# Latent attention: heads in pairs, and no queries, gates or outputs for the meta tokens

**Trace summary.** The page is one execution under the profiler, slowest core; times in us unless marked ns, Lnnn a source line. Parts: engine busy times, 40 slices in busy tenths (PEclk is TensorE's granted clock), DMA queues, the critical chain, the costliest instruction groups (busy, mean ns, idle before and its releaser), DMA issues.

```text
span 1640.2 us, 26894 instructions
## 1 busy us (share of the span) xinstructions
PE 1575.4 (96%) x10602; PEld 1353.2 (83%) x10602; DVE 963.0 (59%) x1884; ACT 818.2 (50%) x2034; POOL 87.5 (5%) x43
## 2 busy tenths in 40 slices
PE   7999899999999998998999999999999899999997
PEld 6698778887899998887888988898888765878775
DVE  3277396455178865887777777777762125565401
ACT  3264444454167764565666666666652125444410
POOL 1143000000000000000000000000000001212100
PEclk9999999999999999999999999999999999999989
DMA  9354132122445555131111011111102523232210
GB/s 357 149 201 155 65 103 99 55 75 78 154 172 188 180 180 180 52 129 52 52 48 57 27 53 53 53 53 52 52 27 85 198 103 129 78 104 78 78 52 26
DMA packets 26157, 167.36 MB, mean 102 GB/s; under 512 B 3632, under 2 KB 6064, under 8 KB 6448
## 3 DMA queue, kind: packets, MB, share of 16 engines
q1 hardware_dynamic: 24848, 164.53, 28.8%
q10 hardware_dynamic: 1184, 1.11, 0.2%
HBM read 164.58 MB, written 1.05 MB: 101 GB/s over the span
## 4 chain that ended last, share of the span: by engine, by line
PE 86%; DVE 5%; ACT 4%; DMA 2%; issue 2%; SPq 0%; DVEq 0%; ACTq 0%
PE bank L700 9%; PE bank L716 8%; PE bank L717 7%; PE bank L718 7%; PE bank L1068 4%; PE bank L1051 4%; PE bank L856 3%; PE bank L802 3%; PE bank L1218 3%; PE bank L730 3%; PE bank L1202 3%; PE bank L1081 3%; PE bank L1053 2%; PE bank L1052 2%; DMA ring<-wstream 2%
## 5 line engine op out<-in xcount | busy, mean ns | idle before, releaser
L632 DVE TENSOR_TENSOR w_lo<-ring,w_hi 128x1024 fp32r<-128x1024 f32 x96 | 121.6, 1269 | 111.9 <-ACT w_hi L1398 111.3
L1398 ACT ACTIVATE w_hi<-ring 128x1024 fp32r<-128x1024 f32 x130 | 136.9, 1056 | 56.2 <-PE bank L718 49.3
L700 PE MATMUL bank<-arena,ring 128*128 128x256 f32 (+1 forms) x624 | 142.8, 389 | 1.2 <-DVE arena L2223 0.6
L632 POOL TENSOR_TENSOR w_lo<-ring,w_hi 128x1024 fp32r<-128x1024 f32 x34 | 85.9, 2526 | 974.0 <-ACT w_hi L1398 974.0
L700 PEld LDWEIGHTS bank<-arena,ring 128*128 128x128 f32 x624 | 119.4, 192 | 22.3 <-DVE arena L2223 1.0
L1366 ACT ACTIVATE arena<-bank 128x272 f32<-128x272 f32 (+3 forms) x165 | 67.1, 408 | 140.4 <-PE bank L718 47.7
L1051 PE MATMUL bank<-x_hi,w_hi_rw 128*128 128x272 f32 x384 | 135.1, 352 | 0.1
L716 PE MATMUL bank<-u_hi,w_hi 128*128 128x256 f32 (+1 forms) x448 | 127.8, 285 | 1.7 <-DVE w_lo L632 1.4
L718 PE MATMUL bank<-u_hi,w_lo 128*128 128x256 f32 (+1 forms) x448 | 127.7, 285 | 0.0
L717 PE MATMUL bank<-u_lo,w_hi 128*128 128x256 f32 (+1 forms) x448 | 127.4, 284 | 0.0
L1053 PE MATMUL bank<-x_hi,ring_lo 128*128 128x272 f32 x384 | 110.8, 289 | 0.0
(11 more groups left out here) (455 smaller groups left out, 4079.0 us busy)
## 6 DMA issues: line engine op xcount, KB each, us to landing
ring<-wstream SPq DMA_DIRECT2D x151, 1024.0 KB, 4.9
con<-consts SPq DMA_DIRECT2D x1, 2520.0 KB, 15.2
h<-xT SPq DMA_DIRECT2D x1, 1024.0 KB, 5.9
arena<-wlora ACTq DMA_DIRECT2D x1, 1024.0 KB, 4.9
outT<-h SPq DMA_DIRECT2D x2, 512.0 KB, 2.9
arena<-decays SPq DMA_DIRECT2D x2, 384.0 KB, 5.5
arena<-decays SPq DMA_DIRECT2D x1, 256.0 KB, 5.7
vec<-vecs SPq DMA_DIRECT2D x1, 252.5 KB, 5.7
```

Of the source, the lines that this page charges most:

```text
L632: ops.tensor_tensor(lo, whole, hi.bitcast(F32), ALU.subtract).then_inc(S(signal), 1)
L700: ins = nc.tensor.matmul(b[:, 0:T], weights(), rhs(k), start=k == 0, stop=k == kt - 1)
L1398: nc.scalar.activation(hi, whole, ACT.Copy).then_inc(S("w_hi_ready"), 1)
```

**Starting point.**

| What | Before |
|---|---|
| median of three runs | 1643.56 us |
| the profiled execution | 1641.98 us, span 1640.2 us |
| TensorE matmul busy | 1575.4 us, 96% |
| VectorE, ScalarE, GpSimd busy | 963.0, 818.2, 87.5 us |
| mean granted TensorE clock | 0.987 |
| granted clock from 1560 to 1580 us, and from 1580 to 1600 us | 0.81, 1.00 |
| first projection of the heads starts | 1371.51 us |
| output product starts | 1564.36 us |
| 1400 to 1420 us: TensorE, VectorE, ScalarE busy | 20.00, 10.12, 9.19 us |
| gate projection of one head, 24 products, starts | 1501.61 to 1504.51 us |
| output product, 256 records of 128x272 (two for each product) | 61.3 us busy |

**Task.**

```python
def _causal_block_attention(q_nope, q_rope, k_nope, k_rope, v):
    L = q_nope.shape[1]                       # 272 = 16 + 256
    scale = (QK_NOPE + QK_ROPE) ** -0.5       # 128 and 64
    bounds = [(0, N_META)] + [(s, min(s + Q_BLOCK, L)) for s in range(N_META, L, Q_BLOCK)]
    outs = []
    for s, e in bounds:
        sc = (jnp.einsum('bqhd,bkhd->bhqk', q_nope[:, s:e], k_nope[:, :e])
              + jnp.einsum('bqhr,bkr->bhqk', q_rope[:, s:e], k_rope[:, :e])).astype(jnp.float32) * scale
        mask = jnp.arange(s, e)[:, None] >= jnp.arange(e)[None, :]
        p = jax.nn.softmax(jnp.where(mask, sc, neg), axis=-1).astype(v.dtype)
        outs.append(jnp.einsum('bhqk,bkhd->bqhd', p, v[:, :e]))
    return jnp.concatenate(outs, axis=1)

def _mla_mixer(x, pos, ...):                  # 16 heads
    h = x @ w_in
    c_q, c_kv, k_rope, g = jnp.split(h, [512, 768, 832], axis=-1)
    q = (_rms_norm(c_q, q_norm) @ w_q_up).reshape(B, L, H, 192)
    q_nope, q_rope = q[..., :128], _rope(q[..., 128:], pos)
    kv = (_rms_norm(c_kv, kv_norm) @ w_kv_up).reshape(B, L, H, 256)
    k_nope, v = kv[..., :128], kv[..., 128:]
    k_rope = _rope(k_rope, pos)
    o = _causal_block_attention(q_nope, q_rope, k_nope, k_rope, v).reshape(B, L, 2048)
    return (o * jax.nn.silu(g)) @ w_out

# second_block: h = h + _rms_norm(m, norm_post[i]) after each layer; return h[:, N_META:]
```

**Modification.** Heads go two at a time. Scores of both heads of a pair are made in one block, first the plain product of each, then the rotary products side by side (head a from partitions 0 to 63, head b from 64 to 127), each head in a bank of its own. Queries, gates, attention outputs and the output product cover the 256 input tokens only; keys and values still cover 272. The meta keys stand in front of each query block, so a head has 144 and 272 score columns, and values are padded with zeros to 128 meta rows. A gate projection now stands between the scores and the first transposes. The order of the weights and of the splits follows.

```diff
+SCORES = META + CH + T2
...
-                project_tokens(lambda k: ckvn[:, k, :], 2, [(0, P), (P, P), (2 * P, META)])
+                project_tokens(lambda k: ckvn[:, k, :], 2, RCH)
...
-    for h in range(AH):
-        if h % 2 == 0:
-            order += [("mla_w_q_up_2", k * P, [(h * 192 + 128, 64), (h * 192 + 320, 64)]) for k in range(4)]
-        order += [("mla_w_q_up_2", k * P, [(h * 192, P)]) for k in range(4)]
-        order += [("mla_w_kv_up_2", k * P, [(h * 256, P)]) for k in range(2)]
+
+    def queries_keys(h):
+        r = [("mla_w_q_up_2", k * P, [(h * 192 + 128, 64), (h * 192 + 320, 64)]) for k in range(4)]
+        for i in (h, h + 1):
+            r += [("mla_w_q_up_2", k * P, [(i * 192, P)]) for k in range(4)]
+            r += [("mla_w_kv_up_2", k * P, [(i * 256, P)]) for k in range(2)]
+        return r
+
+    order += queries_keys(0)
+    for h in range(0, AH, 2):
         order += outs("mla_w_in_2", MLA_G, [h], DT)
+        if h + 2 < AH:
+            order += queries_keys(h + 2)
+        order += outs("mla_w_in_2", MLA_G, [h + 1], DT)
     order += outs("mla_w_out_2", 0, range(8), IT)
...
-            def project_q(hd):
-                if hd % 2 == 0:
-                    project_split(cqn_hi, cqn_lo, 4, T=T2)
-                    raw = pn[0]
-                project_split(cqn_hi, cqn_lo, 4, T=T2)
-                if hd % 2 == 0:
-
-                    pe.wait_ge(S("proj_taken"), raw)
-                    nc.tensor.matmul(bank[2][:, 0:T2], C("perm"), qr[:, (hd // 2) % 2, 0, :], start=True, stop=True)\
-                        .then_inc(S("qr_swapped"), 1)
-
-            def project_k(hd):
+            q_hi, q_lo = cqn_hi, cqn_lo
+
+            def project_rope_q(pair):
+
+                project_split(q_hi, q_lo, 4)
+                raw = pn[0]
+                project_split(q_hi, q_lo, 4)
+                return raw
+
+            def swap_q(pair, raw):
+                pe.wait_ge(S("proj_taken"), raw)
+                nc.tensor.matmul(bank[2][:, 0:T1], C("perm"), qr[:, pair % 2, 0, :], start=True, stop=True)\
+                    .then_inc(S("qr_swapped"), 1)
+
+            def project_k_q_k(pair):
                 project_split(ckvn_hi, ckvn_lo, 2, T=T2)
-                in_ready[hd] = pn[0]
-
-            def scores(hd):
-                q, k = hin[:, hd % 2, 0, :], hin[:, hd % 2, 1, :]
-                r = slice(64 * (hd % 2), 64 * (hd % 2) + 64)
-                qrot, krot = qr[r, (hd // 2) % 2, 2, :], kr[r, 1, :]
-                pe.wait_ge(S("proj_taken"), in_ready[hd])
-                pe.wait_ge(S("qr_ready"), hd // 2 + 1)
-                if hd >= 1:
-                    pe.wait_ge(S("at_masked"), hd)
-                for o, q0, nq, nk in ((bank[3][:, 0:128], 0, P, 128), (bank[3][:, 128:384], P, P, 256), (bank[4][0:META, 0:T2], 2 * P, META, T2)):
-                    nc.tensor.matmul(o, q[:, q0:q0 + nq], k[:, 0:nk], start=True, stop=False)
-                    ins = nc.tensor.matmul(o, qrot[:, q0:q0 + nq], krot[:, 0:nk], start=False, stop=True)
-                ins.then_inc(S("at_scores"), 1)
+                project_split(q_hi, q_lo, 4)
+                project_split(ckvn_hi, ckvn_lo, 2, T=T2)
+                in_ready[pair] = pn[0]
+
+            def project_gate():
+                project_split(u2_hi, u2_lo, DT)
+
+            def scores(pair):
+                pe.wait_ge(S("proj_taken"), in_ready[pair])
+                pe.wait_ge(S("qr_ready"), pair + 1)
+                if pair >= 1:
+                    pe.wait_ge(S("at_masked"), 2 * pair)
+                first, second = (0, 0, META + CH), (META + CH, P, T2)
+
+                def plain(j, at, q0, nk, **kw):
+
+                    return nc.tensor.matmul(bank[3 + j][:, at:at + nk], hin[:, j, 0, q0:q0 + P], hin[:, j, 1, 0:nk], **kw)
+
+                def rotary(j, at, q0, nk, **kw):
+
+                    r = slice(64 * j, 64 * j + 64)
+                    return nc.tensor.matmul(bank[3 + j][:, at:at + nk], qr[r, pair % 2, 2, q0:q0 + P], kr[r, 1, 0:nk], **kw)
+
+                for j in range(2):
+                    plain(j, *first, start=True, stop=False)
+                for j in range(2):
+                    rotary(j, *first, start=False, stop=True)
+                for j in range(2):
+                    rotary(j, *second, start=True, stop=False)
+                for j in range(2):
+                    plain(j, *second, start=False, stop=True).then_inc(S("at_scores"), 1)
 
             def transpose_probs(hd):
-                pb = hd % 2
+                p = pr[:, hd % 2, :]
                 pe.wait_ge(S("at_probs"), hd + 1)
                 if hd >= 1:
                     pe.wait_ge(S("at_pT_taken"), hd)
-                for o, src, n in ((bank[6][:, 0:128], pr[:, pb, 0:128], P), (bank[6][:, 128:256], pr[:, pb, 128:256], P),
-                                  (bank[6][:, 256:272], pr2[0:META, pb, 0:128], META),
-                                  (bank[6][:, 272:400], pr[:, pb, 256:384], P), (bank[6][:, 400:416], pr2[0:META, pb, 128:256], META),
-                                  (bank[6][0:META, 416:432], pr2[0:META, pb, 256:272], META)):
-                    ins = nc.tensor.transpose(o, src, C("ident", n, n))
+
+                for o, at in ((bank[6][:, 0:P], META), (bank[6][:, P:2 * P], 2 * META + CH), (bank[6][:, 2 * P:3 * P], SCORES - P),
+                              (bank[5][:, 0:P], 0), (bank[5][:, P:2 * P], META + CH)):
+                    ins = nc.tensor.transpose(o, p[:, at:at + P], C("ident"))
                 ins.then_inc(S("at_pT"), 1)
 
             def values(hd):
@@ -1319,31 +1344,38 @@
                 if hd >= 1:
                     pe.wait_ge(S("at_o_taken"), hd)
                 v = slice(hd * P, (hd + 1) * P)
-                nc.tensor.matmul(bank[7][:, 0:T2], vt[:, 0, v], pT[:, pb, 0:T2], start=True, stop=False)
-                nc.tensor.matmul(bank[7][:, P:T2], vt[:, 1, v], pT[:, pb, 272:416], start=False, stop=False)
-                nc.tensor.matmul(bank[7][:, 2 * P:T2], vt[0:META, 2, v], pT[0:META, pb, 416:432], start=False, stop=True)\
+                nc.tensor.matmul(bank[7][:, 0:T1], vt[:, 1, v], pT[:, pb, 0:T1], start=True, stop=False)
+                nc.tensor.matmul(bank[7][:, P:T1], vt[:, 2, v], pT[:, pb, T1:3 * P], start=False, stop=False)
+                nc.tensor.matmul(bank[7][:, 0:T1], vt[:, 0, v], pT[:, pb, 3 * P:], start=False, stop=True)\
                     .then_inc(S("at_o"), 1)
...
-            pe.wait_ge(S("mla_lo"), 2 + DT + 4)
-            project_q(0)
-            project_k(0)
-            project_split(u2_hi, u2_lo, DT, T=T2)
+            pe.wait_ge(S("mla_lo"), 2 + 4)
+            raw = project_rope_q(0)
+            project_k_q_k(0)
+            swap_q(0, raw)
             pe.wait_ge(S("kr_ready"), 1)
-            for hd in range(AH):
-                scores(hd)
-                if hd >= 1:
-                    transpose_probs(hd - 1)
-                if hd + 1 < AH:
-                    project_q(hd + 1)
-                if hd >= 1:
-                    values(hd - 1)
-                if hd + 1 < AH:
-                    project_k(hd + 1)
-                    project_split(u2_hi, u2_lo, DT, T=T2)
-            transpose_probs(AH - 1)
-            values(AH - 1)
+            pe.wait_ge(S("mla_lo"), 2 + 4 + DT)
+            for pair in range(AH // 2):
+                a, b = 2 * pair, 2 * pair + 1
+                more = pair + 1 < AH // 2
+                scores(pair)
+                project_gate()
+                transpose_probs(a)
+                if more:
+                    raw = project_rope_q(pair + 1)
+                else:
+                    project_gate()
+                values(a)
+                if more:
+                    swap_q(pair + 1, raw)
+                transpose_probs(b)
+                if more:
+                    project_k_q_k(pair + 1)
+                values(b)
+                if more:
+                    project_gate()
             pe.wait_ge(S("at_o_taken"), AH)
-            project_and_sum(lambda k: om[:, k, :], IT, T2)
+            project_and_sum(lambda k: om[:, k, :], IT, T1)
...
+            def exponential(hd):
+                pb = hd % 2
+                act.wait_ge(S("at_max"), hd + 1)
+                for i, cut in enumerate((slice(0, META + CH), slice(META + CH, SCORES))):
+                    ins = nc.scalar.activation(pr[:, pb, cut], pr[:, pb, cut], ACT.Exp, scale=SCALE_A, bias=nm[:, pb, 2 + i:3 + i],
+                                               accum_out=nm[:, pb, 4 + i:5 + i])
+                ins.then_inc(S("at_exp"), 1)
...
-            take_q(0)
-            take_k_gate(0)
-            for hd in range(AH):
-                pb = hd % 2
-                if hd >= 1:
-                    take_pT(hd - 1)
-                if hd + 1 < AH:
-                    take_q(hd + 1)
-                act.wait_ge(S("at_max"), hd + 1)
```

(217 more changed lines are left out.)

**Predicted.** TensorE was taken to bound the attention stage; 25 us from eight pairs, less 7 of waits, plus 4, 3.5 and 3.5 at the end, gave near 29 us, a few more with rotary overlap: 1612 us, range 1602 to 1622.

**Outcome.** The kernel now needs 2.8% less time.

The changed kernel takes 1596.93 us, the median of four runs (1595.18 to 1597.54), beside 1643.38 us for the kernel before in the same series: a ratio of 0.9717, 95% interval 0.9701 to 0.9734. The profiled execution took 1597.16 us, with a span of 1595.4 us.

What follows compares the result with a forecast made beforehand.

Steps and rivals of the forecast that it cites:

- That TensorE bounds the attention: From first projection to output product TensorE is full, so TensorE time removed is time saved while the softmax stays hidden.
- The price of two heads' scores in the new order: Attention scores: 3.6 us for two heads in place of 6.2, with 3.2 for products and about 0.4 for changes.
- a few more: Scores: unsized extra gain beyond the near 29 us sum if the two heads' rotary products overlap.
- The 144-column product: Scores: four products of 144 columns per pair of heads, each 0.34 us from start to start.
- The two changes between 128 and 64 rows: Scores: contraction rows change twice for two heads, not ten times, costing about 0.4 us together.
- The transposes: Transposes of the probabilities: five even ones save 0.25 us a pair.
- The values: Value products of the heads: cost 0.2 us more a pair.
- The projections: Projections in the attention: shorter ones save 0.5 us a pair, by proportion.
- the wait behind the gate: Transposes come after only one gate projection (2.9 us), so TensorE waits 0.6 us a pair for the softmax.
- The start: Start of the attention heads: a wait of 2 us, part of the 7 us that come back.
- The end: End of attention: last heads' waits shrink about 4 us, steadier clock saves 3 to 4, output product 3.5.
- The way to a slower kernel: Both heads' softmax chain exposed in every pair, some 4 us wait against 3.2 saved, clock falling: 1650 us; slower 0.03.

**Why the prediction was right on the direction and wrong on the size.**

The forecast was 1612 us, with a range of 1602 to 1622; the kernel went from 1643.4 to 1596.9 us. The main cause of the gain is TensorE time of the attention scores: they fell from 49.7 to 18.5 us over the 16 heads, 31.2 of the 46.5 us gained (1.6 less if a tail is counted with them that the trace books late: in the new kernel the projection behind the scores starts 0.03 us after their last record, and its first product takes 0.2 us longer than its successors).

**That TensorE bounds the attention, so that its time counts in full: right.** With the score products of the 16 meta queries dropped from 15 heads of the old kernel, and nothing else, the kernel was 17.7 us shorter; those products had taken 1.12 us a head, 16.8 us in all.

**The price of two heads' scores in the new order: right in its mechanism, mis-sized at 3.6 us for a pair; it measured 2.3.** This is the term that failed most, by 1.3 us a pair or some 10 us in all (0.2 us a pair of this is the late booked tail). Three things were in it, two of them wrong:

- The forecast took the two heads' 64-row rotary products one after another, and left their overlap to "a few more". They do overlap: the four take 0.90 us. With both heads' products put on the same 64 partitions they took 1.60 us, and the kernel 1603.6 us. That is 0.7 us a pair, 5.6 us; the rest of that kernel's 6.7 us fits a lower granted clock in its first pair (0.83 from 1380 to 1400 us, 1.00 in the changed kernel).
- The 144-column product was priced at 0.34 us, from the distance to a neighbour of 16 rows in the old kernel. That distance held a change of shape. In the new kernel the records of plain products of 144 columns, two for each product, start 0.12 us apart, so a product is 0.24 us (two take 0.59, 0.1 of it the change behind them): 0.1 less for each of four, 0.4 us a pair.
- The two changes between 128 and 64 rows were put at 0.4 us together. That was right: in the trace the record ahead of each change and the one behind it take about 0.1 us more each, 0.4 us in all. Standing together is the larger part of what the order gives: with plain and rotary products in turns, on the same sizes, the scores took 4.27 us a pair in place of 2.31, and the kernel 1612.0 us.

Overlap 0.7, four products 0.4 and the late booked tail 0.2 make the 1.3 us.

So the 31.2 us divide so, at the full clock: 17.9 for the meta queries (16 heads at 1.12), 15.7 for the order (8 pairs at 4.27 less 2.31; 5.6 of them by the overlap), less 2.4 that wider products take back (4.27 us a pair in turns, where the old kernel without its meta queries took 3.97). The Trainium skill, in "TensorEngine Tiling (Array Packing)", section "Tiling Modes", says that a change of the tiling mode drains TensorE and that different tiles work independently. The prices in the traces fit both: 0.65 us for a plain product of 272 columns in turns where one among its own kind costs 0.46, and 0.90 in place of 1.60 us for the rotary block.

**The transposes, put at a gain of 0.25 us a pair: the kind of cost was missed, and with it some 6 us.** They fell from 17.6 to 9.2 us, about 1 us a pair. The forecast counted transposes, six against five. A good part of the cost was the change between 128-row and 16-row pieces: the old kernel's same six, sorted by shape, took 0.72 us in place of 0.97, and that kernel was 3.2 us shorter. Five of one shape take 0.47; how the last 0.25 us divide between the sixth piece and the changes that sorting leaves was not measured.

**The values, put at a cost of 0.2 us a pair: the wrong sign.** They fell from 21.7 to 16.8 us. Most of this is at the end, where the last two heads' values had stood in the open; but in the middle too a head's values take 1.08 us with three full products, against 1.12 with one of only 16 rows, which alone had taken 0.32. By these rows, padding the meta rows to 128 cost TensorE nothing; it was not tried alone.

**The projections, put at 0.5 us a pair, and the wait behind the gate, put at 0.6: near.** A projection product went from 0.126 to 0.120 us from start to start; over 84 of them that is 0.5 us a pair. The profile books 0.30 us as the wait for the probabilities, and from the gate's last product to the first transpose it is 0.46 us more than the usual step. With the wait at the start and the late booked tails, the projections went from 100.5 to 101.6 us. The chain from mask to transposes is 3.6 us with the second head's mask in it, so it nearly fits behind the gate.

**The start, put at 2 us: near.** The first scores wait 1.53 us for the rotated queries, and one projection 0.73 us for its bank.

**The end, put at 11 us for the waits, the clock and the output product: near in sum, not in its terms.** The waits, put at 4 us, gave 2.3: the values and transposes of the last heads lost waits of 1.86, 0.66 and 0.66 us, and one of 0.85 us is left. The clock, put at 3 to 4 us, gave more: it had been 0.93 from 1540 to 1560 us and 0.81 from 1560 to 1580, by an estimate 20 x 0.07 + 20 x 0.19 = 5.2 us at the full clock, partly in the waits themselves, and the changed kernel shows 1.00 at this place. The output product with its norm is 5.2 us shorter: 3.5 are the 16 columns less, as forecast, and about 1.6 its first records, which in the old kernel started some 0.45 us apart and later 0.23; this is a part of the clock's 5.2.

**The way to a slower kernel, a softmax chain of both heads in the open in each pair, did not come about:** the wait behind the gate is a tenth of the 4 us that it needed.

**What to carry to other kernels.**

When TensorE is full, look for pieces of another shape between the full ones: in these traces a change of shape cost about 0.1 us on the records at either side of it, where a full product of 272 columns costs 0.46. Put products of one shape together, give products of half the rows to different halves of the partitions and stand them side by side (here each had a bank of its own; a shared one was not tried), and pad a small remainder to a full tile where the space is there. Read the price of a product from a stretch of its own kind, since the distance to a neighbour of another shape holds the change.

**What the runs showed of the hardware that was not expected.**

The overlap is nearly whole: in the trace the second head's rotary product begins 0.007 us behind the first's, and eight records fill 0.90 us where they fill 1.60 on the same rows.

Once in the kernel after, VectorE's scaling of the second head's probabilities took 2.74 us for two instructions, where the first head's took 0.56. The second of the two began 0.08 us behind a subtraction on GpSimd and ended 0.16 us behind it. The timeline shows both:

```profile
1463.41 2.74 DVE L2698 TENSOR_SCALAR sq<-sq,arena 128x144 f32<-128x144 f32 x2
...
1463.54 2.46 POOL L639 TENSOR_TENSOR w_lo<-ring,w_hi 128x1024 fp32r<-128x1024 f32 x1 [7.31 <-ACT w_hi L1430]
```

The Trainium skill, in "SBUF — State Buffer", section "Summary: rules for kernel authors", says that when VectorE in a two-port mode and GpSimd run at the same time, the second to issue is blocked until the first finishes. Starts and ends here fit that, and so do five other scalings that overlap such a subtraction: they began ahead of it and kept their 0.35 us. Whether the scaling runs in such a mode, no run here shows. It costs nothing here, as the second head's transposes start without a wait.
